# Moving two modulation units per layer from the recurrence's levels to the differential mixer

## What was changed

The 40 modulation units that the fillings hold are the same and in the same order, but the differential mixer takes 16 and 9 of them in place of 14 and 7, and the recurrence 8 and 7 in place of 10 and 9. As `fill_plan` spreads the work evenly over a mixer's slots, the slots of the other pieces shift as well.

```diff
@@ def fill_plan():
     mods = [("mod", l, j, i) for l, js in ((0, range(2, 6)), (1, range(6))) for j in js for i in range(4)]
-    counts = {("NA", 0): 0, ("SW", 0): 0, ("DA", 0): 14, ("HG", 0): 10, ("NA", 1): 0, ("SW", 1): 0, ("DA", 1): 7, ("HG", 1): 9}
+    counts = {("NA", 0): 0, ("SW", 0): 0, ("DA", 0): 16, ("HG", 0): 8, ("NA", 1): 0, ("SW", 1): 0, ("DA", 1): 9, ("HG", 1): 7}
```

## What the kernel has to compute

```python
def adaln_params(cond, w_mod, b_mod):
    return jnp.split(jax.nn.silu(cond) @ w_mod + b_mod, 6, axis=-1)
...
    for layer in range(DEPTH):
...
        mod_l = [m[:, None, :] for m in adaln_params(c, w_mod[layer], b_mod[layer])]
        mod_c = adaln_params(c_ctx, w_mod[layer], b_mod[layer])
        p_l = split_cols(modulate(x, norm1_g[layer], mod_l[0], mod_l[1]) @ w_in[layer])
        p_c = split_cols(modulate(ctx, norm1_g[layer], mod_c[0], mod_c[1]) @ w_in[layer])
        a_l, a_c = diff_attention(p_l[0:3], p_c[0:3], da_q_gain[layer], da_k_gain[layer], da_lambda[layer],
                                  da_sub_gain[layer], lam_init, rope_da, need_ctx)
        b_l, b_c = hgrn2_mixer(p_l[3:8], p_c[3:8], lower_bounds[layer], hg_out_gain[layer], need_ctx)
```

## The kernel as it stood

| | before |
|---|---|
| median of 3 runs | 2334.16 us |
| profiled execution, its time | 2332.5 us |
| profiled execution, its span | 2330.7 us |
| mean granted TensorE clock | 0.941 |
| TensorE matmuls busy | 2095.5 us (90%) |
| VectorE busy | 999.5 us (43%) |
| ScalarE busy | 784.6 us (34%) |
| GpSimd busy | 697.1 us (30%) |
| chain that ended last | TensorE 76%, VectorE 9%, ScalarE 7% |

### Profiler output for the unedited kernel

The page is one execution under the profiler, slowest core; times in us unless marked ns, Lnnn a source line. Parts: engine busy times, 40 slices in busy tenths (PEclk is TensorE's granted clock), DMA queues, the critical chain, the costliest instruction groups (busy, mean ns, idle before and its releaser), DMA issues.

```text
span 2330.7 us, 31996 instructions
## 1 busy us (share of the span) xinstructions
PE 2095.5 (90%) x13292; PEld 1752.7 (75%) x13292; DVE 999.5 (43%) x1771; ACT 784.6 (34%) x1281; POOL 697.1 (30%) x573
## 2 busy tenths in 40 slices
PE   5799898878978899999999988998978788999998
PEld 3678786757767788888888866777767667778787
DVE  2545547845674541222213253445847644221222
ACT  1533323423443531222213153223435445232231
POOL 0231211011732323223232222223014433444542
PEclk9899998989988999999999998998989879999999
DMA  8220010451321111212212123010242311322222
GB/s 281 48 71 19 21 35 19 163 140 39 109 73 55 55 55 55 73 55 63 65 55 72 55 45 74 19 37 23 88 109 79 109 55 59 104 91 91 91 91 73
DMA packets 179216, 169.72 MB, mean 73 GB/s; under 512 B 29232, under 2 KB 176128, under 8 KB 178944
## 3 DMA queue, kind: packets, MB, share of 16 engines
q1 hardware_dynamic: 176704, 161.12, 22.6%
q10 hardware_dynamic: 2368, 6.55, 0.9%
HBM read 159.79 MB, written 2.10 MB: 69 GB/s over the span
## 4 chain that ended last, share of the span: by engine, by line
PE 76%; DVE 9%; ACT 7%; issue 3%; DMA 2%; SPq 2%; POOL 1%; DVEq 0%; ACTq 0%; POOLq 0%
PE gp L841 56%; PE sp L1047 3%; PE gp L1084 2%; PE sp L1193 2%; PE tp L1064 1%; SPq L692 1%; PE gp L869 1%; POOL HGx_kd L744 1%; PE sp L1038 1%; DVE small L2073 1%; ACT nt L1372 1%; PE sp L888 1%; PE sp L948 1%; PE op L1064 1%; PE op L1084 1%
## 5 line engine op out<-in xcount | busy, mean ns | idle before, releaser
L756 POOL TENSOR_TENSOR wlo<-raw,whi 128x512 fp32r<-128x512 f32 x392 | 524.6, 1370 | 1348.2 <-ACT whi L1339 1266.8
L841 PE MATMUL gp<-xhi,whi 128*128 128x512 f32 (+1 forms) x1486 | 542.2, 365 | 36.1 <-DVE xlo L1875 21.4
L841 PE MATMUL gp<-xhi,wlo 128*128 128x512 f32 (+1 forms) x1486 | 528.5, 356 | 0.0
L841 PE MATMUL gp<-xlo,whi 128*128 128x512 f32 (+1 forms) x1408 | 502.9, 357 | 0.0
L841 PEld LDWEIGHTS gp<-xhi,whi 128*128 128x128 f32 x1486 | 288.9, 194 | 86.2 <-issue 11.3
L1339 ACT ACTIVATE whi<-raw 128x2048 fp32r<-128x2048 f32 x98 | 186.9, 1908 | 454.2 <-PE gp L841 424.2
L841 PEld LDWEIGHTS gp<-xhi,wlo 128*128 128x128 f32 x1486 | 287.9, 194 | 41.0
L841 PEld LDWEIGHTS gp<-xlo,whi 128*128 128x128 f32 x1408 | 273.7, 194 | 38.6 <-issue 2.0
L841 PE MATMUL gp<-hhi,whi 128*128 128x512 f32 (+1 forms) x768 | 276.5, 360 | 9.6 <-issue 5.0
L841 PE MATMUL gp<-hlo,whi 128*128 128x512 f32 (+1 forms) x768 | 274.9, 358 | 0.0
L841 PE MATMUL gp<-hhi,wlo 128*128 128x512 f32 (+1 forms) x768 | 274.7, 358 | 0.0
(11 more groups left out here) (349 smaller groups left out, 3210.0 us busy)
## 6 DMA issues: line engine op xcount, KB each, us to landing
raw<-in_w_ff SPq DMA_DIRECT2D x64, 1024.0 KB, 5.4
raw<-in_w_mod SPq DMA_DIRECT2D x48, 1024.0 KB, 5.2
raw<-in_w_in SPq DMA_DIRECT2D x20, 1024.0 KB, 5.4
raw<-in_w_in SPq DMA_DIRECT2D x24, 256.0 KB, 4.4
raw<-in_w_out SPq DMA_DIRECT2D x8, 768.0 KB, 4.7
bias<-e SPq DMA_DIRECT2D x96, 32.0 KB
xin<-in_x ACTq DMA_DIRECT2D x1, 2048.0 KB, 9.6
raw<-in_w_out SPq DMA_DIRECT2D x16, 128.0 KB, 4.8
```

Source lines behind the costliest of these rows:

```text
L756: nc.gpsimd.tensor_tensor(wlo[:, s % 2, ks, :], raw[:, index[splits[s]] % 2, ks, :], whi[:, s % 2, ks, :].bitcast(F32), ALU.subtract).then ...
L841: mm = pe.matmul(out, lhs, rhs, start=(i == 0 and j == 0), stop=(i == KT - 1 and j == 2))
```

## On the chip

Run time went up by 0.57%.

The changed kernel takes 2350.05 us, the median of four runs (2346.22 to 2353.06), against 2333.98 us for four runs of the kernel before: a ratio of 1.0057, 95% interval 1.0041 to 1.0074, or about 13 us (the two medians lie 16 us apart). It is slower, as forecast, but by about three times the forecast 4.8 us and outside the range.

The account below looks back on a forecast made before the run. TensorE and the hand-over of weights were taken to bound the kernel where the change acts. 4.1 + 5.0 - 3.1 - 1.2 = +4.8 us, from 2334.2 to 2339.0 us, range 2334.5 to 2343.0 us.

Parts of the forecast that it names:

- The recurrence gives back 4.3 us: Recurrence, both layers: two units fewer per layer save at most 2.8 us each; taken as 1.2 and 3.1 us.
- the last row moves one level forward: Recurrence, layer 1: the last row's earlier level saves 0.3 us more, making 3.1 us.
- GpSimd's 24.5% of the chain in layer 0: Recurrence, layer 0: GpSimd holds 24.5% of the chain, rows only 5.5%, so only 1.2 us is saved.
- The hand-over of HGf0 and HGf1: Mixer's end, layer 1: last row moves behind last weighing and a further unit, HGf0's issues directly before HGf1's; 5.0 us later.
- The hand-over in layer 0: Mixer's end, layer 0: the row freeing HGf0 moves from slot 22 to 23, ending near 498.2 us, 4.1 us later.
- the forecast's own price: Modulation unit on TensorE: row 1.04 us plus turn 0.34 us, about 1.4 us; up to 2.8 us per mixer layer.

Follow-up runs that it names:

- both undone: Changed kernel with ScalarE's split of w_out's first unit behind the last exponentials and the mixer's last two rows put back earlier; 2332.94 us, ratio 0.9987.

## Afterwards

### Why the forecast had the sign and missed the size

**The main cause.** The largest cause of the slowdown, and of the miss, is ScalarE's order in the recurrence. Its split of the first unit of `w_out`, the output projection's weights, is placed behind the row that frees that unit's buffer; with fewer rows spread over the same levels, this row came one level earlier, and the split fell ahead of two more exponentials in layer 0 and of two in layer 1 where there had been none. ScalarE then sat idle for 6.6 and 6.4 us until the load had landed, the exponentials that stand behind the split in its instructions ran only when it was done (at 670.29 us in layer 0, for a split from 668.48 us on), and the levels waited for them. With nothing undone but this order, the changed kernel took 1.0004 of the time before in place of 1.0057, and its recurrence fell from 108.7 to 102.9 us in layer 0 and from 82.6 to 77.5 us in layer 1, 10.9 us in all. About 3 us of that the kernel before lost as well, so about 8 us are the change's. Moving those rows by one level in the kernel before, with all its counts as they were, made it 0.24% slower (0.13 to 0.34%, about 5.6 us of the 13) and its recurrence 9.2 us longer in the traces. So the change's share of this loss is 6 to 9 us, and the runs do not fix it better.

**The recurrence gives back 4.3 us (1.2 in layer 0, 3.1 in layer 1): this step failed.** The forecast counted a row and a turn at 1.38 us and even took "the last row moves one level forward" for a gain of 0.3 us. It looked at TensorE's rows, and put at nothing what ScalarE does behind the last row but one. The two stages together were 2.5 us longer in the changed kernel's trace, 6.8 us off the forecast, out of the 9.4 us by which the four stages missed it. What the moved work itself gives back was judged about right in layer 1 and too low in layer 0: with the last rows in the same slots, the kernel with eight and seven units has a recurrence 4.1 and 2.6 us shorter than the one with ten and nine (108.7 against 112.7 us, 82.6 against 85.2 us), 6.7 us for four units where 5.5 us is their plain time on TensorE. So GpSimd's 24.5% of the chain in layer 0 was no reason to count on only 1.2 us there. A like wait of 3.6 us stood in the recurrence of layer 0 before the change; it was in the trace to be read.

**The hand-over of HGf0 and HGf1, the recurrence's first two weight units, comes 5.0 us later in layer 1: about right.** The mixer's stage grew by 4.7 us in the changed kernel's trace, and its last two stretches, where the hand-over lies, by 3.9 us (from 17.1 to 21.1 us); the last row had moved behind the last weighing and HGf1's issues came directly behind HGf0's. HGf1 landed 8.3 us after the last row where it had landed 7.2 us after it. With the last two rows one slot earlier these stretches took 17.5 us and the stage 95.0 us, 1.1 us above the 93.9 us before. The same move with ScalarE's order undone as well brought the stage from 101.3 to 96.6 us, and the two stretches from 21.2 to 17.5 us.

**The hand-over in layer 0 comes 4.1 us later: the stage did grow, by 7.0 us, but not for this.** The forecast set the moved row at the time of the old last row plus a unit. But the old last row had stood behind a wait for VectorE's softmax; the moved row follows the last value chunk and two short transposes, so the row that frees HGf0's slot of `raw` ends 11.5 us after the tenth output's copy where it had ended 11.2 us after it. The mixer's end, from that copy on, was 25.8 us before and 25.9 us after. The growth lies ahead of it. Half of the 7.0 us, 3.4 us, is one stretch that took 23.7 us at a granted clock of 0.78 in the changed kernel's trace alone; the three other traces with 16 units take 20.1 to 20.2 us there, at 1.00, so this part did not repeat. Over all the traces the stage took 134.1 and 130.8 us in the two traces with 14 units and 137.1 to 141.0 us in the four with 16, 6.5 us more in the mean, of which two more units are 2.8 us by the forecast's own price. The rest goes with a lower clock. From the seventh output to the tenth the mixer took 32.8 us at a granted clock of 1.00 in the faster trace with 14 units (34.3 us in the other, which has 0.93 in the first of the two stretches), and 37.3 to 38.9 us in the four with 16, at 0.93 in the first stretch and 0.76 or 0.87 in the second; one unit of 1.4 us accounts for a third of the 4.5 us between 32.8 and 37.3 us.

The clock bears on the recurrence too. In the changed kernel TensorE sat idle for 3.21 us from 667.8 us on, waiting for ScalarE. Its granted clock was 1.00 from 661 us until then and 0.52 from 671.01 to 677.20 us, almost all of it at the lower of its two levels (1.2 of 2.4 GHz), and the next row took 1.81 us in place of 1.04 us, so the wait was in part paid a second time:

```profile
675.45 1.81 PE gp L869 x16
```

The Trainium skill, page "TensorE: Matmul & The Clock Gate", Part 1, puts it so: "the default state is throttled, and activity releases the throttle." The row of 1.81 us behind the idle time agrees with that. The mixer's stretches do not plainly follow from it: TensorE was busy for 22.84 of 24.59 us in the one at 0.93, and for 19.64 of 21.39 us in the one at 1.00, about the same share. What lowered the clock there stays open.

**What stays open besides.** The part of the mixer's growth in layer 0 that is the clock was read from traces and not isolated by a run. The value of the mixer's end in the whole time rests on a difference of 0.23% between kernels whose intervals overlap and on one of 0.17%; the stages of layer 1 carry it. The version with both undone is at 0.9987 (0.9974 to 1.0001), which can't be told from no change.

### What to carry to other kernels

When work is spread evenly over slots, changing how much there is moves all of it, and every engine that keys its own steps to those slots moves too: list for each engine which in-order step sits behind the moved one, and whether that step waits for a load. A wait that an engine with idle time takes for a later stage costs nothing only if nothing the present stage needs stands behind it in the same queue; here one place in such a queue, in each of two layers, was worth 10 to 11 us of the traced stages, where a moved unit itself costs 1.4 us. Before pricing a moved piece at the time of the piece that it replaces, check what that piece was waiting for.

### What the runs showed that was not expected

- The kernel before held a smaller form of the same loss: with ScalarE's split behind the exponentials, the recurrence of layer 0 takes 102.9 us, 4.8 us less than the 107.7 us before, and the two rows and turns fewer explain 2.8 us of that by their plain time.
- The granted clock was below 1.00 in stretches of the mixer where TensorE had more to do, at 0.93 in one and 0.76 or 0.87 in the next; 24 matmuls of a projection piece took 4.00 us in the first of them in the changed kernel, and 2.95 us in the same mixer before the change.
- Unchanged stages differ between profiles by up to 3.3 us with the clock (the mixer of layer 0 with 14 units: 134.1 us at a clock of 0.91 and 130.8 us at 0.94), so the +1.0 and +1.5 us of the recurrence between the traces before and after say little by themselves; that ScalarE's order costs something there rests on the runs that moved it.
